# Attention's score bias carried inside K by q, with a new order of each step

### What is the reference?

```python
for l in range(2):
    shift, scale, gate = split(silu(c) @ w_ada[l] + b_ada[l])
    h = rms(x) * norm_gain[l] * (1 + scale) + shift
    q, k, v, g_attn, u, v_gm, g_gm = split(h @ w_in[l])
    q, k = rms(q) * q_gain, rms(k) * k_gain
    scores = q @ k.T / sqrt(64) - slope[head] * abs(kpos - qpos)
    scores = where(abs(kpos - qpos) <= 128, scores, -1e30)   # keys: 3 blocks of 128
    attn = softmax([scores, sink])[..., :-1] @ v
    gm = u * (w_s @ rms(v_gm) + b_s)                         # in chunks of 128
    y = concat([attn * silu(g_attn), gm * silu(g_gm)])
    x = x + gate * (y @ w_out[l])
```

### Which lines change?

The bias goes into the rows of K by q that were zero. In `Kz[kv]` the 64 idle rows hold the distances of 128 keys to 64 queries, and in the new tile `Qz[..][kv]` the idle rows hold slope x identity (64 x 64) for each of 4 heads; the product of the two is the bias, with 262144 for a masked distance. Since the distances differ for the three key blocks and the two halves of the queries, K is kept in six copies that ScalarE writes, two activations a unit. A score is then two matmuls of 256 columns each. q is placed by two VectorE operations in the place of one. Every step has a new order on all engines, the banks of a step are the same in both layers, ga and gg of the second layer go to `WA` in step 8, `Wout` is loaded by column halves, ada1 comes in 12 pieces, and WsT is loaded ahead of u.

```diff
-    WB = sb("WB", [128, 8 * 1792], BF16)
+    WB = sb("WB", [128, 8 * 768], BF16)
+    spare = sb("spare", [128, 2048], BF16)
-    Kz = [sb(f"Kz{kv}", [128, 8 * 128], BF16) for kv in range(2)]
+    Kz = [sb(f"Kz{kv}", [128, 6, 6 * 128], BF16) for kv in range(2)]
+    Kn = sb("Kn", [128, 256], BF16)
-    Ec = sb("Ec", [128, 6, 512], BF16)
-    QnT = [sb(f"QnT{i}", [128, 4, 256], BF16) for i in range(2)]
+    Qz = [[sb(f"Qz{i}_{kv}", [128, 4, 256], BF16) for kv in range(2)] for i in range(2)]
...
         def score(p, i, kv, r):
...
-            pe.wait_ge(d_tab, 16)
-            nc.tensor.matmul(sc[:], lhsT=identb, rhs=Ec[:, kv * 3 + r, :], start=True, stop=False)
+            sc4 = sc.rearrange("p (a b) -> p a b", a=4)
             n, j = keys(p, i, r)
-            pe.wait_ge(s_kp, n.u + 1)
+            pe.wait_ge(s_far, 1)
+            pe.wait_ge(s_kp, 2 * n.u + kv + 1)
             pe.wait_ge(s_qn, 2 * p.g + 2)
-            nc.tensor.matmul(sc[:], lhsT=Kz[kv][:, kslot(n, j) * 128:(kslot(n, j) + 1) * 128],
-                             rhs=QnT[p.g % 2][:, :, i * 128:(i + 1) * 128], start=False, stop=True).then_inc(s_sc, 1)
+            for h in range(2):
+                m = nc.tensor.matmul(sc4[:, :, h * 64:(h + 1) * 64], lhsT=Kz[kv][:, 2 * r + h, kplace(n, j)],
+                                     rhs=Qz[p.g % 2][kv][:, :, i * 128 + h * 64:i * 128 + (h + 1) * 64],
+                                     start=True, stop=True)
+            m.then_inc(s_sc, 1)
...
+        def copy_k(n):
+            ac.wait_ge(s_kn, n.u + 1)
+            ac.wait_ge(s_sc, scored(n))
+            for kv in range(2):
+                half = slice(kv * 64, (kv + 1) * 64)
+                v = Kn[half, 0:n.w]
+                c = kplace(n, 0).start
+                nc.scalar.activation(
+                    out=Kz[kv][half, :, c:c + n.w],
+                    in_=bass.AP(tensor=v.tensor, offset=v.offset, ap=[list(v.ap[0]), [0, 6], list(v.ap[1])]),
+                    func=AF.Copy).then_inc(s_kp, 1)
...
         def q_place(p, jp, bk):
...
-            nc.vector.scalar_tensor_tensor(
-                out=QnT[p.g % 2][:, 2 * jp:2 * jp + 2, :].rearrange("p a b -> p (a b)"), in0=ps[bk][:],
-                scalar=qg_col[:, p.l:p.l + 1], in1=tq[jp][:], op0=ALU.mult, op1=ALU.mult).then_inc(s_qn, 1)
+            for kv in range(2):
+                half = slice(kv * 64, (kv + 1) * 64)
+                x = nc.vector.scalar_tensor_tensor(
+                    out=Qz[p.g % 2][kv][half, 2 * jp:2 * jp + 2, :].rearrange("p a b -> p (a b)"), in0=ps[bk][half],
+                    scalar=qg_col[half, p.l:p.l + 1], in1=tq[jp][half], op0=ALU.mult, op1=ALU.mult)
+            x.then_inc(s_qn, 1)
...
         def step(g):                                     # gpsimd
...
+            if g == 8:
+                po.wait_ge(s_ga, 18)
+                load_sec(1, "ga")
+                po.wait_ge(s_gg, 18)
+                load_sec(1, "gg")
...
             if g == 4:
-                po.wait_ge(s_ada1, 6)
-                for k in ("ga", "gg", "kv", "q"):
-                    load_sec(1, k)
+                po.wait_ge(s_ada1, 12)
+                load_sec(1, "kv")
+                load_sec(1, "q")
```

More of the change, by code:

```diff
@@ L173, in build_program @@
     at = 0
-    for k in ("ga", "gg", "kv", "q"):
+    for k in ("kv", "q"):
         n = SECS[k][1]
@@ L191, in build_program @@
     d_gate0 = [sem(f"d_gate0_{k}") for k in range(2)]
-    d_ada1 = [sem(f"d_ada1_{k}") for k in range(3)]
+    d_ada1 = [sem(f"d_ada1_{k}") for k in range(4)]
     d_w = {k: sem("d_w" + k) for k in SECS}
@@ L249, in done_with, with scored @@
         return sum(p.unit.u <= n.u - 3 for p in pairs)
+    def scored(n):
+        return max([12 * p.g + (i * 2 + kv) * 3 + r + 1 for p in pairs for i in range(2) for kv in range(2)
+                    for r in range(3) if keys(p, i, r)[0].u == n.u - 3], default=0)
     def nth_x(n):
@@ L270, in after, with ada1_part @@
         return next((m for m in units[n.u + 1:] if m.xslot == n.xslot), None)
-    def banks(g):
-        return (0, 2) if g < 8 else (2, 0)
-    def ada1_piece(g, k):
+    bA, bB, bC, bD = 0, 7, 1, 2
+    def ada1_part(g, k):
         return (g - 2) * 2 + k if 2 <= g <= 4 else None
@@ L301, in ada0, with gate0 @@
             drained[0] = (s_adad, 1)
-        def gate0():
+        def gate0(hf, bk):
             pe.wait_ge(s_condbc, 1)
[L305 to L313, removed]
+            pg = bank(bk)
+            for kc in range(8):
+                pe.wait_ge(d_gate0[kc // 6], 16)
+                m = nc.tensor.matmul(pg[:], lhsT=condbc[:, kc, :], rhs=gate0_st[kc][:, hf * 512:(hf + 1) * 512],
+                                     start=(kc == 0), stop=(kc == 7))
+            m.then_inc(s_g0, 1)
+            drained[bk] = (s_adad, 2 + hf)
@@ L315, in ada1 @@
         def ada1(g, k, bk):
-            pc = ada1_piece(g, k)
-            if pc is None:
+            part = ada1_part(g, k)
+            if part is None:
                 return
-            pe.wait_ge(d_ada1[pc % 3], 16 * (pc // 3 + 1))
-            w = ada1_st[pc % 3]
             pada = bank(bk)
-            if pc < 4:
-                for dc in range(4):
-                    for kc in range(8):
[L325 to L330, removed]
@@ L331, in ada1 @@
-            m.then_inc(s_ada1, 1)
-            drained[bk] = (s_adad, 4 + pc)
+            for pc in (2 * part, 2 * part + 1):
+                pe.wait_ge(d_ada1[pc % 4], 16 * (pc // 4 + 1))
+                w = ada1_st[pc % 4]
+                if pc < 8:
+                    for dc in range(2):
+                        c = 2 * (pc % 2) + dc
+                        for kc in range(8):
+                            m = nc.tensor.matmul(pada[:, c:c + 1], lhsT=w[:, kc, dc * 128:(dc + 1) * 128],
+                                                 rhs=cond_bf[:, kc:kc + 1], start=(kc == 0), stop=(kc == 7))
+                else:
+                    c = 256 * (pc % 2)
+                    for kc in range(8):
+                        m = nc.tensor.matmul(pada[:, c:c + 256], lhsT=condbc[:, kc, :], rhs=w[:, kc, :],
+                                             start=(kc == 0), stop=(kc == 7))
+                m.then_inc(s_ada1, 1)
@@ L467, in step @@
             turns, kvs = turn_at(g), kv_at(g)
[L468 to L474, removed]
             score(a, 0, 0, 0)
-            if g != 1:
-                out(prev, 1, 0, x)
             score(a, 0, 0, 1)
-            if g != 1:
-                out(prev, 1, 1, 7)
+            project(a, "ga", 0, bA, s_ga, s_sg)
@@ L481, in step @@
+            project(a, "ga", 1, bB, s_ga, s_sg)
+            project(a, "gg", 0, bC, s_gg, s_sgg)
             score(a, 0, 0, 2)
[L482 to L488, removed]
-            score(a, 0, 1, 0)
[L490 to L494, removed]
@@ L495, in step @@
-            for n in kvs[:-1]:
-                k_norm(n, x)
-            weigh(a, 0, 0)
+            project(a, "gg", 1, bD, s_gg, s_sgg)
+            project(a, "u", 0, bA, s_u, s_ug)
+            score(a, 0, 1, 0)
+            if g == 1:
+                gate0(0, bB)
+            else:
+                out(prev, 1, 0, bB)
+            k_proj(kvs[0], bC)
+            ada1(g, 0, bA)
+            weigh(a, 0, 0)
+            if g == 8:
+                turn(turns[0], 0, bA)
+                turn(turns[0], 1, bD)
+            else:
+                vgm(a, 0, bD)
@@ L498, in step @@
             score(a, 0, 1, 1)
+            k_norm(kvs[0], bC)
+            score(a, 0, 1, 2)
             if g == 1:
[L500 to L511, removed]
@@ L512, in step @@
-            if b:
[L513 to L526, removed]
+                gate0(1, bA)
+                out(prev, 0, 0, bB)
+            else:
+                out(prev, 1, 1, bA)
@@ new lines, in step @@
+            if g == 8:
+                vgm(a, 0, bD)
+            if b and g != 1:
+                project(b, "q", 0, bB, s_q, s_qn)
+            score(a, 1, 0, 0)
+            weigh(a, 0, 1)
+            v_proj(kvs[0], bC)
+            if g == 1:
+                out(prev, 0, 1, bA)
+                out(prev, 1, 0, bB)
+            if g == 8:
+                k_proj(kvs[1], bA)
+            project(a, "u", 1, bD, s_u, s_ug)
+            if g == 1:
+                out(prev, 1, 1, bA)
+                project(b, "q", 0, bB, s_q, s_qn)
@@ L527, in step @@
+            if g == 8:
+                v_proj(kvs[1], bC)
+                k_norm(kvs[1], bA)
+            gmlp(a, 0, bA)
+            if b:
+                q_norm(b, 0, bC)
             score(a, 1, 0, 1)
+            score(a, 1, 0, 2)
+            vgm(a, 1, bD)
             if b:
-                q_norm(b, 0, x)
-                project(b, "q", 1, 1, s_q, s_qn)
-            score(a, 1, 0, 2)
+                project(b, "q", 1, bA, s_q, s_qn)
+            ada1(g, 1, bC)
             score(a, 1, 1, 0)
+            if turns:
+                turn(turns[-1], 0, bC)
@@ L533, in step @@
+            score(a, 1, 1, 1)
```

(193 more changed lines are left out.)

173 lines of the change are left out of this document (67 added, 106 removed).

### What does the profiler show before the change?

How to read it: one execution, slowest core, us unless ns; L and a number is a source line. 1 busy time by engine, 2 the same in 40 slices (tenths; PEclk the granted TensorE clock), 3 DMA queues, 4 the chain that set the end, 5 groups by cost and what they waited for, 6 DMA issues and landing times.

```text
span 730.5 us, 14331 instructions; the slowest of 8 cores (728.2 to 730.5 us)
## 1 busy us (share of the span) xinstructions
PE 664.6 (91%) x5029; PEld 438.5 (60%) x5029; DVE 415.6 (57%) x750; ACT 405.3 (55%) x760; POOL 73.0 (10%) x119
## 2 busy tenths in 40 slices
PE   0368589999999999999799999999999999999995
PEld 0356264666676666666457666666666666666652
DVE  0262255656565565657575657565666565665664
ACT  2137353565554566566466566666666666665550
POOL 7020000101000020101001110000000000000000
PEclk9999799999999999999999999999999999999997
DMA  8999992684543288031303629030302030200001
GB/s 150 187 204 198 236 167 65 145 173 98 107 105 70 87 132 215 30 87 44 103 1 91 115 57 196 36 87 31 87 31 87 30 88 30 58 31 30 30 31 57
DMA packets 16066, 69.50 MB, mean 95 GB/s; under 512 B 1908, under 2 KB 2036, under 8 KB 13180
## 3 DMA queue, kind: packets, MB, share of 16 engines
q0 software_dynamic: 5616, 31.72, 25.9%
q1 hardware_dynamic: 10380, 36.86, 15.7%
HBM read 79.59 MB, written 17.83 MB: 133 GB/s over the span
## 4 chain that ended last, share of the span: by engine, by line
PE 83%; DMA 6%; DVE 4%; issue 3%; ACT 2%; POOL 1%; another core or an unknown queue 1%; DVEq 0%; ACTq 0%; SPq 0%; POOLq 0%
PE ps L384 31%; PE ps L460 16%; PE ps L395 7%; PE ps L443 6%; PE ps L425 5%; PE ps L429 5%; DMA sb_WA<-w_q 5%; PE ps L339 2%; PE ps L407 2%; PE ps L370 2%; PE ps L353 2%; PE ps L404 1%; PE ps L415 1%; DMA sb_xh<-x 1%
## 5 line engine op out<-in xcount | busy, mean ns | idle before, releaser
L704 ACT ACTIVATE sb_PT<-ps 128x512 bf16<-128x512 f32 x204 | 120.3, 594 | 90.9 <-PE ps L429 89.6
L384 PE MATMUL ps<-sb_hT,sb_WA 128*128 128x256 bf16 x1408 | 166.3, 275 | 3.0 <-DMA sb_WA<-w_q 1.8
L384 PEld LDWEIGHTS ps<-sb_hT,sb_WA 128*128 128x128 bf16 x1408 | 138.4, 99 | 28.9 <-issue 4.8
L1170 POOL TENSOR_TENSOR sb_rden<-sb_rden,sb_sg 128x512 f32<-128x512 f32 x34 | 39.2, 1153 | 599.2 <-ACT sb_rden L713 599.2
L384 PE MATMUL ps<-sb_hT,sb_WB 128*128 128x256 bf16 x768 | 87.7, 273 | 0.4 <-DVE sb_ug L888 0.4
L958 DVE TENSOR_TENSOR ps<-ps,sb_gate_bc 128x512 f32<-128x512 f32 x68 | 47.4, 698 | 68.2 <-PE ps L460 68.2
L425 PE MATMUL ps<-sb_Ec,sb_mats 128*128 128x512 bf16 x204 | 77.8, 381 | 8.5 <-ACT sb_PT L704 8.5
L384 PEld LDWEIGHTS ps<-sb_hT,sb_WB 128*128 128x128 bf16 x768 | 74.5, 98 | 12.8 <-issue 0.5
L429 PE MATMUL ps<-sb_QnT,sb_Kz 128*128 128x512 bf16 x204 | 77.8, 381 | 0.0
L460 PE MATMUL ps<-sb_Wout,sb_yTa 128*128 128x512 bf16 x272 | 71.5, 386 | 3.9 <-DVE sb_yTa L946 3.0
L946 DVE TENSOR_TENSOR sb_yTa<-ps,sb_rden 64x512 bf16<-64x512 f32 x68 | 46.7, 686 | 45.4 <-POOL sb_rden L1170 44.8
(11 more groups left out here) (107 smaller groups left out, 781.6 us busy)
## 6 DMA issues: line engine op xcount, KB each, us to landing
x<-sb_xres SPq DMA_DIRECT2D x18, 512.0 KB, 4.1
sb_xres<-x SPq DMA_DIRECT2D x17, 512.0 KB, 4.9
out<-sb_xres SPq DMA_DIRECT2D x16, 512.0 KB, 2.6
sb_xres<-xin SPq DMA_DIRECT2D x14, 512.0 KB, 5.7
sb_WB<-ada POOLq DMA_DIRECT2D x6, 1024.0 KB, 13.4
sb_Wout<-w_out POOLq DMA_DIRECT2D x4, 1024.0 KB, 44.2
sb_WB<-ada POOLq DMA_DIRECT2D x7, 512.0 KB, 20.5
sb_xres<-xin POOLq DMA_DIRECT2D x4, 512.0 KB, 47.5
```

The source lines that it names most:

```text
L384: m = nc.tensor.matmul(pj[:, jj * 256:(jj + 1) * 256], lhsT=W[:, kc, c0:c0 + 128], rhs=H[:, kc, :], start=(kc == 0), stop=(kc == 7))
L704: nc.scalar.activation(out=PT[kv * 3 + r][:], in_=ps[3 + t % 2][:], func=AF.Exp).then_inc(s_pt, 1)
```

### How fast was the old version?

| of the profiled execution | |
|---|---|
| time | 731.5 us |
| span of the slowest core (core 1) | 730.5 us |
| TensorE matmul busy | 664.6 us (91%), x5029 |
| VectorE busy | 415.6 us (57%) |
| ScalarE busy | 405.3 us (55%) |
| GpSimd busy | 73.0 us (10%) |
| bias matmul, 128x512 | x204, 381 ns each |
| K by q matmul, 128x512 | x204, 381 ns each |
| share of TensorE in the chain that ended last | 83% |

### What was expected?

TensorE, never idle in the steady stretch, was taken to bound the kernel. 731.5 - 43 for narrower scores + 5 (3 for K copies, 2 for start and turn) = 693 us, 8 times in 10 between 685 and 706 us.

### What happened to the run time?

New time over old: 0.9552, so faster.

| | before | after |
|---|---|---|
| median of the runs | 731.42 us (731.13 to 731.74) | 698.75 us (697.72 to 699.37) |
| ratio, 95% interval | | 0.9552 (0.9535 to 0.9568) |
| span of the slowest core | 730.5 us (core 1) | 696.7 us (core 5) |
| spans of the eight cores | 728.2 to 730.5 us | 689.4 to 696.7 us |
| TensorE matmul busy | 664.6 us (91%) | 619.8 us (89%) |

What follows compares the result with a forecast made beforehand.

Steps and rivals of the forecast that it cites:

- The mechanism: Scores on TensorE: two matmuls of 256 columns replace two of 512, saving 43 us over 204 scores, all on the path.
- the steady step: One of 17 steps in the steady stretch: from some 37 us to about 34.5 us.
- this term at 0.21 us a score: TensorE's scores: 2 x (0.215 - 0.109) = 0.21 us saved for each of 204, 43 us in all.
- The rest of TensorE's work is the same in another order.: TensorE outside the scores: same work reordered, with no term of its own in the forecast time.
- The way to the other side that the forecast named: ScalarE behind, K copies delaying exponentials 3 us a step, turn waiting for weights: about 738 us; slower given 4%.
- The copies of K, allowed 0.2 us a step: ScalarE's two copies, about 1.5 us each, between exponentials can hold TensorE up: 0.2 us a step, 3 us in all.
- Start and turn, allowed 2 us: Longer fills and K copies in the start, and second-layer ga and gg loaded only in step 8: 2 us.

### Why was the prediction nearly right?

The forecast was 693 us, with a range of 685 to 706 us; measured were 698.75 us against 731.42 us before. The mechanism was the one that was forecast, the steady step came out as forecast partly by luck, and what the start and the turn of the layers cost was put too low.

**The main cause.** The kernel is faster because TensorE streams half the columns for each score. With the new order kept and only the bias scheme put back (its own matmul of 512 columns, K and q written as before) the kernel took 730.76 us, 0.9984 of before; the change is at 0.9552. With K copied once instead of six times, one of the 17 steps takes 34.07 us in the steady stretch, against 36.63 us with the old bias in the same order: 2.56 us for 12 scores, 0.213 us each. The forecast had this term at 0.21 us a score, from the spacing of matmuls in the trace (0.215 us for 512 columns, 0.109 us for 256), and it held. The Trainium skill, "TensorE: Matmul & The Clock Gate", section "Back-to-back issue gap", gives for an isolated matmul at the full clock N / 2.4 + 2.5 ns, which is 216 and 109 ns for 512 and 256 columns; the trace agrees, with 0.215 and 0.109 us. The same section has about 131 ns for 512 columns in a sustained stream; these streams stayed at 215 ns, and the measurement decides.

**"The rest of TensorE's work is the same in another order."** The work is the same, but the forecast gave the order no part in the time, and that missed. In the steady stretch the new order with the old bias took 36.63 us a step, where the kernel before took 36.98. The copies of K put the same 0.35 us back (34.42 against 34.07 us), so that the step came to 34.42 us, near the forecast's 34.5: two terms that cancel, which is luck. Over the whole kernel the order by itself is worth only 1.2 us. But the new bias in the old order took 787.71 us, 0.0752 or 55 us more than the kernel before, with a step of 40.95 us. There the copies of K hold ScalarE for 2.97 us just ahead of the exponential that frees a score bank; TensorE stops for 1.44, 1.29 and 0.53 us one after the other, and comes back at half its clock (matmuls of 512 columns 0.42 us apart, granted clock 0.83 over these 10 us). With the same copies placed in two pieces the old order took 754.24 us, with a single copy 737.44 us. Even then its step was 37.45 us, 3.4 us over the new order with a single copy: work of other engines that had fitted beside the wider scores no longer did, though how much of this is due to the narrower scores and how much to writing q in two halves stays open. The way to the other side that the forecast named, ScalarE behind with its copies and a time of some 738 us, is thus real, and with the six copies in one place it is worse than it was priced; the new order is what avoids most of it.

**The copies of K, allowed 0.2 us a step.** Mis-sized. Their duration was right (1.5 us forecast, 1.48 us measured), but each steady step is 0.35 us longer for them, and the one at which the turn from the first layer to the second begins is 4 to 5 us longer (48.22 us on the slowest core, against 42.76 us with a single copy; 46.4 to 48.3 against 42.7 to 44.4 us over six cores of each). There two copies hold ScalarE for 2.97 us, TensorE stops for 0.45 and 1.37 us, and the eight matmuls of 512 columns behind the stops take 3.13 us instead of 1.89. With K copied once the kernel took 692.59 us, 0.95% less than the change, some 7 us. ScalarE is busy for 65% of the span; an average with room says nothing of the one exponential that comes behind a block of 3 us.

**Start and turn, allowed 2 us.** Also mis-sized, and put on the wrong load. In the slowest core's profiles the start gained 12.9 us where 16.8 were due, and the four steps around the turn of the layers gained nothing where 10.2 were due; behind the turn 4.5 us more were gained than were due. TensorE never waited for ga and gg, but for the output weights of the second layer, 1.6 to 6.1 us on the eight cores: their load is issued when the last output projection of the first layer has read them, and that projection now stands later in the step. With the six copies in the old order and the same loads, no core waited for them at the turn. Without this load the kernel took 693.97 us, 0.79% less, some 6 us. Narrower scores make this wait longer, as the load takes what it took (14.7 us from issue to landing, 15.4 before) and TensorE is back sooner: with the old bias in the new order the eight cores waited 0.8 to 2.8 us for these weights, with the new bias and a single copy 2.7 to 6.2 us. For the weights of u, in the start, the same comparison shows no such rise (3.5 to 6.5 us and 2.8 to 6.1 us).

### What carries over to other kernels?

When the busiest engine is never idle, take its saving per instruction from start-to-start spacing, and expect the full saving in the steady stretch; but look for what else the removed work was beside: list the waits that ended just under it, and try more than one order before judging the idea. The same scheme was 4.5% faster in one order and 7.5% slower in another. When a step comes out as forecast, check its parts: here two terms of 0.35 us cancelled. Extra work for an engine at 55% should go in short pieces, away from the operation that frees the next bank. Weights that are reloaded in the middle of a kernel should have their last reader early in its step, since their load starts behind it and took as long with less compute around it.

### What did the runs show of the hardware?

TensorE came down to 1.2 GHz behind stops of which none was as long as 1.5 us. In the old order there were three stops within 5 us (1.44, 1.29, 0.53 us), and from 570 to 573 us the granted clock was 0.50 and matmuls of 512 columns came 0.42 us apart, not 0.21. In the change, where the turn from the first layer to the second begins, there were two, 0.45 and 1.37 us, and the eight matmuls of 512 columns behind them took 3.13 us instead of 1.89. With stops of 0.75, 0.15 and 0.53 us in the old order with a single copy the granted clock stayed at 1.00.

A copy costs very different times on two engines. In the start of the changed kernel VectorE spreads the distances over the idle rows of K and the slopes over those of q; the groups of instructions there, from 20 to 60 us, have

```profile
L1014 DVE COPY sb_Kz<-sb_tq 64x4608 bf16<-64x4608 bf16 x2 | 2.7, 1354 | 0.0
...
L1019 DVE COPY sb_Qz<-sb_tq 64x1024 bf16<-64x1024 bf16 x4 | 1.5, 416 | 0.0
```

The longer one is 4608 elements in 1.354 us, 3.4 in a ns, where ScalarE's copies of K take 1.48 us for 1536, about 1.04 in a ns. The Trainium skill, "ScalarE: Activation LUTs", section "Rules for kernel authors", has VectorE up to about three times as fast for each element, in bf16 with a single source; the trace agrees, with 3.3, for copies of different lengths. By a line through the two rows (0.416 us for 1024 elements, 1.354 us for 4608) a K copy of 1536 on VectorE would take some 0.55 us, an estimate; it was not tried.
